# Intra-chunk decay levels of an HGRN2 layer: column halves of 64 tokens or column quarters of 32

## The chip, the core and the metric

One core of a Trainium2 chip runs the whole program, so there is one slowest core and it is this one. The metric is the device time of one execution in microseconds (us). Three executions of the kernel before took 319.0, 318.89 and 318.38 us: a median of 318.89 us. One more execution was recorded by the hardware profiler, and every duration below is from that one.

## What is computed

A decoder trunk of two layers on 256 tokens of width 1024, all in fp32: first an attention layer (three branches, not touched here), then an HGRN2 layer, a gated linear recurrence with 8 heads of 128 key and 128 value channels. The HGRN2 layer in the reference, cut to what matters:

```python
q = silu(q_raw); f = lb + (1 - lb) * sigmoid(f_raw); k = 1 - f; logf = log(f)
def step(state, inp):                      # chunks of tokens, in order
    b = cumsum(lfc, axis=2)
    o_inter = einsum('bhtk,bhkv->bhtv', qc * exp(b), state)
    decay = exp(where(causal, b[t] - b[s], -inf))
    att = einsum('bhtk,bhsk,bhtsk->bhts', qc, kc, decay)
    o = o_inter + einsum('bhts,bhsv->bhtv', att, vc)
```

For each head, token t weighs token s at or before it by the sum over key channels of q(t) k(s) times the product of the forget gates f between them. Then come a norm per head, a gate silu(z), the output projection and the final norm.

## The kernel before, in words

The program is written by hand for five engines; a string of letters (`ORDER`, then `H_ORDER` for the second layer) fixes the order of steps on TensorE, and each other engine walks through the same list and does its own part of a step when it comes to it. Every step owns one of 8 PSUM banks. `filled` semaphores tell that TensorE has filled a bank, `drained` semaphores (`taken` in the code) that it has been emptied.

The attention weights of the HGRN2 layer are built without the reference's chunk loop, by levels. The 256 tokens are two chunks c of 128, the 8 heads two groups hh of 4. `LEVELS` is 1, 2, 4, 8, 16, 32, 64: at level s, a block of 2s tokens gets its lower-left part, the second s tokens attending to the first s. Between two levels DVE multiplies q and k in place by the gate products that move their reference point (`decay`, line 1164, one call for each hh); so a level needs the `decay` before it, and that `decay` must wait until both chunks' matmuls of the level before have read q and k. The steps are `("lev", lv, hh, c)`, with lv 0 and 2 to 7, four steps for each lv in the banks 4 to 7:

- lv 0: DVE makes products q*k of equal and of neighbouring tokens (`products`, lines 1167 to 1184, tile `prod`); TensorE sums them over the channels with a stationary matrix of ones (tile `one_cols`, 64 columns, so the sums land on 64 rows at once), a call for each half e of the chunk. DVE masks the sums with a folded identity (line 1421) and puts in the neighbours (line 1427).
- lv 2 to 6 (s = 2 to 32): for each of 4 heads and each half e of 64 tokens one call: the half's 64 keys are stationary and land on the half's 64 rows, the 32 later queries of its blocks stream. The two halves use the two column halves of the array. Results go into `attd` (64 columns for each head, the two halves of the chunk side by side on rows): lv 2, 3 and 4 by DVE with a predicated copy (line 1433), lv 5 and 6 (`RECT_LV`) by ACT with plain copies of rectangles (line 1006). After lv 6 ACT copies the two halves from `attd` into `attn`, the 128 by 128 matrix (line 1013).
- lv 7 (s = 64): one call for each head, 64 stationary keys, 64 queries; ACT copies into `attn` (line 1018).

fp32 calls run as two passes, each with a load of the stationary columns (LDWEIGHTS) and a MATMUL; all matmuls are recorded at the helper's line 589. Between the level steps TensorE works through slices of the gate projection z (tile names `w_hi`, `w_lo`, `h_hi`, `h_lo`; six matmuls of 512 columns a slice). The order there is, with l for a level step and z for a slice: zz llll zz llll zz llll z llll z llll z llll zz llll z oo z, where the seven groups llll are lv 0, 2, 3, 4, 5, 6, 7, and `oo` are the outputs of chunk 0, `("o", 0, hh)`: attn times v. `o` waits for ACT's copy of lv 7 of its own hh and for all of ACT's copies into the halves of `attn` (`halves_set`). Two more pieces of work stand on DVE among the levels: pairs of `w_lo` (line 1105, the low part of split weights), one pair after lv 0 and one after lv 2. GpSimd zeroes the part of `attn` that no copy writes (line 1544) after lv 0.

Of the kernel before, what the change touches and what calls it, by code (L numbers as in the profile page):

```python
# [21 lines left out]
P = 128  # L22
# [3 lines left out]
TT = S // P  # L26
# [4 lines left out]
HH = 8  # L31
# [45 lines left out]
PROD_W = HD + HD // 2  # L77
PROD_LAG = (5, 2)
RECT_LV = (LAST_LV - 2, LAST_LV - 1)
# [153 lines left out]
def program(nc, t_in, out):  # L233
    with ExitStack() as ctx:
# [17 lines left out]
        one_cols = sb("one_cols", [P, HD])  # L252
# [6 lines left out]
        l_mask = sb("l_mask", [P, len(LEVELS) - 1, HD], U8)  # L259
# [61 lines left out]
        prod = sb("prod", [P, 2, 2 * TT, 4 * PROD_W], F32, pr)  # L321
# [8 lines left out]
        attd = y_hg[:, 1].rearrange("p (t h q) -> p t h q", t=TT, h=HH)  # L330
# [33 lines left out]
        fold_set = sem("fold_set")  # L364
        eps_set = sem("eps_set")
# [221 lines left out]
        def _(pe):  # L587
# [18 lines left out]
            for n, (step, banks) in enumerate(SCHEDULE):  # L606
# [181 lines left out]
                elif kind == "lev":  # L788
                    _, lv, hh, c = step
                    if lv == 0:  # L790
                        pe.wait_ge(one_cols_set, 1)
                        pe.wait_ge(prod_set, 2 * hh + 2)
                        for e in range(2):
                            rows = slice(e * HD, (e + 1) * HD)
                            m = mm(ps[rows, 0:4 * PROD_W], one_cols[:], prod[:, hh, 2 * c + e], True, True)
                        m.then_inc(filled[b], 1)
                        continue
                    pe.wait_ge(qk_up, 2 * (lv - 2) + hh + 1)
                    for j in range(4):
# [18 lines left out]
                elif kind == "o":  # L818
                    _, c, hh = step
                    wait_taken(pe, ("lev", LAST_LV, hh, c))  # L820
                    pe.wait_ge(halves_set, 8)
# [32 lines left out]
        def _(act):  # L854
# [33 lines left out]
            for n, (step, _) in enumerate(SCHEDULE):  # L888
                kind, key = step[0], bank_key(step)
                if LAST.get(key) == n:  # L890
# [105 lines left out]
                    elif kind == "lev" and step[1] in RECT_LV:  # L996
                        _, lv, hh, c = step
                        s = LEVELS[lv - 1]
                        wait_full(act, key)
                        wait_taken(act, ("lev", RECT_LV[0] - 1, hh, c))  # L1000
                        for at in range(0, P, 2 * s):
                            rows = slice(at, at + s)
                            col = at % HD
                            dst = attd[rows, c, 4 * hh:4 * hh + 4, col + s:col + 2 * s]
                            src = ps[rows, 0:2 * HD].rearrange("p (h t) -> p h t", h=4)[:, :, col // 2:col // 2 + s]
                            m = nc.scalar.activation(dst, src, ACT.Copy)
                        m.then_inc(taken(key), 1)
                        for e in range(2 * (lv == RECT_LV[-1])):
                            if e == 0:
                                wait_taken(act, key)  # L1010
                                act.wait_ge(attn_zero, 1)
                            rows = slice(e * HD, (e + 1) * HD)
                            nc.scalar.activation(attn[rows, c, 4 * hh:4 * hh + 4, rows], attd[rows, c, 4 * hh:4 * hh + 4],
                                                 ACT.Copy).then_inc(halves_set, 1)
                    elif kind == "lev" and step[1] == LAST_LV:
                        _, lv, hh, c = step
                        wait_full(act, key)
                        nc.scalar.activation(attn[0:HD, c, 4 * hh:4 * hh + 4, HD:P],
                                             ps[0:HD, 0:4 * HD].rearrange("p (h t) -> p h t", h=4), ACT.Copy).then_inc(taken(key), 1)
# [19 lines left out]
                    if key == ("pb", V_F0, 0):  # L1039
                        act.wait_ge(levels_in, 16)  # L1040
                        for e in range(2):
                            rows = slice(e * HD, (e + 1) * HD)
                            nc.scalar.activation(l_mask[rows], l_land[rows, 0:len(LEVELS) - 1, rows], ACT.Copy).then_inc(masks_cast, 1)
# [42 lines left out]
        def _(dve):  # L1086
# [79 lines left out]
            def products(hh):  # L1166
# [5 lines left out]
                dve.wait_ge(masks_cast, 2)  # L1172
                same = prod[:, hh, :, 0:4 * HD].rearrange("p b (h t) -> p b h t", h=4)
                halves = lambda ap: ap[:, hs].rearrange("p h (b t) -> p b h t", t=HD)
                V.tensor_tensor(same, halves(kb), halves(qa), ALU.mult).then_inc(prod_set, 1)
# [3 lines left out]
                near = prod[:, hh, :, 4 * HD:4 * PROD_W].rearrange("p b (h n) -> p b h n", h=4)  # L1179
                pair = lambda ap: ap[:, hs].rearrange("p h (b n u) -> p b h n u", n=HD // 2, u=2)  # L1180
# [32 lines left out]
            for n, (step, _) in enumerate(SCHEDULE):  # L1213
                kind, key = step[0], bank_key(step)
                if LAST.get(key) == n:
# [199 lines left out]
                    elif kind == "lev":  # L1415
# [4 lines left out]
                        if lv == 0:  # L1420
                            V.tensor_tensor(dst, ps[:, 0:4 * HD].rearrange("p (h t) -> p h t", h=4), bc(fold[:], 4, 1),
                                            ALU.mult).then_inc(diag_put, 1)
                            dve.wait_ge(masks_cast, 2)
# [192 lines left out]
```

## Time and profile before

| | before |
|---|---|
| median of three executions | 318.89 us (318.38 to 319.0) |
| span of the profiled execution | 316.8 us |
| time of the executions outside that span | about 2.1 us (318.89 - 316.8) |
| TensorE (PE) busy | 307.6 us, 97% of the span |
| VectorE (DVE) busy | 240.4 us, 76% |
| ScalarE (ACT) busy | 183.8 us, 58% |
| GpSimd (POOL) busy | 47.0 us, 15% |

The times in the rows below count from the start of the span. The profile gives no device time for the profiled execution besides its span; the difference of 2.1 us lies before the program's first and after its last instruction. A matmul counts as busy until its modelled end, and matmuls overlap, so a busy share of 97% says that TensorE hardly stood still, not that it ran at its peak. The name `bank` is any PSUM bank.

### The profile page before, as it was taken

What the parts mean: (1) busy time and instruction counts of PE and PEld (TensorE: products, weight loads), DVE (VectorE), ACT (ScalarE), POOL (GpSimd) and SP (SyncE); (2) the same over time, 40 slices, a digit from 0 to 9 for tenths busy, and PEclk for the clock granted to TensorE, in tenths of its full rate; (3) what the DMA queues carried; (4) which work ended last, traced back from release to release, by engine and by line L of the source; (5) the groups of instructions that cost most, each with busy time, mean ns of one, the idle gap of its engine ahead of it and who ended that gap; (6) DMA issues with size and microseconds to landing.
All of it is one profiled execution on the core that took longest, in us unless ns stands there. A gap on an engine that the chain in (4) does not pass through costs nothing.

```text
span 316.8 us, 5853 instructions
## 1 busy us (share of the span) xinstructions
PE 307.6 (97%) x2228; PEld 262.8 (83%) x2228; DVE 240.4 (76%) x423; ACT 183.8 (58%) x387; POOL 47.0 (15%) x51
## 2 busy tenths in 40 slices
PE   7999999999999999999999999999999989999993
PEld 5899788878899788877788889999997768888882
DVE  3969987899799878988748824477878997498941
ACT  4885262467794775866545744775264307897432
POOL 1003003031412341656000100000000100222000
PEclk9999999999999999999999999999999999999998
DMA  7999894756604800160270984374915233002011
GB/s 226 398 383 356 275 371 149 240 228 139 128 2 92 177 0 2 24 241 2 72 263 6 357 290 155 115 260 134 336 69 173 94 129 142 1 2 66 2 66 66
DMA packets 27819, 49.34 MB, mean 156 GB/s; under 512 B 2376, under 2 KB 6736, under 8 KB 27792
## 3 DMA queue, kind: packets, MB, share of 16 engines
q1 hardware_dynamic: 24896, 44.32, 43.0%
q10 hardware_dynamic: 2384, 2.63, 2.5%
q0 software_dynamic: 512, 2.03, 1.9%
q8 instruction: 18, 0.29, 0.4%
q14 instruction: 9, 0.07, 0.1%
HBM read 47.92 MB, written 1.05 MB: 155 GB/s over the span
## 4 chain that ended last, share of the span: by engine, by line
PE 78%; DVE 15%; issue 3%; DMA 2%; ACT 1%; SPq 0%; DVEq 0%; ACTq 0%
PE bank L589 73%; DVE w_lo L1105 3%; PE bank L768 2%; DVE nmax L1353 2%; DMA x_res<-in_x 2%; DVE qk L1164 1%; DVE prob_t L1365 1%; PE bank L633 1%; PE bank L691 1%; ACT prob L974 1%; DVE y_hg L1433 1%; DVE zT L1309 1%; PE bank L835 1%; DVE y_hg L1427 0%; DVE q L1280 0%
## 5 line engine op out<-in xcount | busy, mean ns | idle before, releaser
L1105 DVE TENSOR_TENSOR w_lo<-raw,w_hi 128x1024 fp32r<-128x1024 f32 (+1 forms) x80 | 86.8, 1138 | 19.3 <-ACT w_hi L865 19.3
L865 ACT ACTIVATE w_hi<-raw 128x1024 fp32r<-128x1024 f32 (+1 forms) x80 | 72.6, 966 | 15.7 <-PE bank L589 12.4
L589 PE MATMUL bank<-w_hi,h_hi 128*128 128x512 f32 x192 | 78.0, 406 | 0.0
L589 PE MATMUL bank<-w_hi,h_lo 128*128 128x512 f32 x192 | 75.1, 391 | 0.0
L589 PE MATMUL bank<-w_lo,h_hi 128*128 128x512 f32 x192 | 74.9, 390 | 0.0
L589 PE MATMUL bank<-h_hi,w_hi 128*128 128x256 f32 x224 | 64.7, 289 | 0.0
L589 PE MATMUL bank<-h_hi,w_lo 128*128 128x256 f32 x224 | 63.4, 283 | 0.0
L589 PE MATMUL bank<-h_lo,w_hi 128*128 128x256 f32 x224 | 63.4, 283 | 0.0
L589 PEld LDWEIGHTS bank<-h_lo,w_hi 128*128 128x128 f32 x224 | 42.9, 192 | 0.3
L589 PEld LDWEIGHTS bank<-h_hi,w_hi 128*128 128x128 f32 x224 | 43.0, 192 | 0.2
L589 PEld LDWEIGHTS bank<-h_hi,w_lo 128*128 128x128 f32 x224 | 42.9, 192 | 0.0
L589 PEld LDWEIGHTS bank<-w_hi,h_lo 128*128 128x128 f32 x192 | 36.0, 188 | 7.7
L589 PEld LDWEIGHTS bank<-w_hi,h_hi 128*128 128x128 f32 x192 | 36.2, 188 | 7.6 <-issue 1.0
L589 PEld LDWEIGHTS bank<-w_lo,h_hi 128*128 128x128 f32 x192 | 36.2, 188 | 6.5
L974 ACT ACTIVATE prob<-bank,nmax 128x128 f32<-128x128 f32 (+1 forms) x64 | 26.2, 421 | 15.3 <-DVE nmax L1353 12.2
L502 POOL TENSOR_TENSOR prob<-prob,scl 128x512 f32<-128x512 f32 x24 | 26.7, 1114 | 39.2 <-DVE scl L1136 19.8
L1164 DVE TENSOR_TENSOR qk<-qk,ft 128x1024 f32<-128x1024 f32 x12 | 14.5, 1229 | 4.9 <-PE bank L589 4.9
L1353 DVE TENSOR_REDUCE nmax<-bank 128x2 f32<-128x512 f32 (+1 forms) x24 | 16.4, 682 | 0.9 <-PE bank L589 0.8
L589 PEld LDWEIGHTS bank<-qk 128*64 128x64 f32 (+1 forms) x368 | 13.9, 140 | 3.7 <-issue 3.6
L589 PE MATMUL bank<-k,q 128*128 128x256 f32 x96 | 16.3, 296 | 0.0
L589 PE MATMUL bank<-qk 128*64 128x32 f32 (+2 forms) x368 | 14.7, 226 | 1.3 <-DVE qk L1164 1.3
L768 PE MATMUL bank<-ident,prob 128*128 128x128 f32 x96 | 14.2, 275 | 0.0
(207 smaller groups left out, 400.4 us busy)
## 6 DMA issues: line engine op xcount, KB each, us to landing
raw<-in_hg SPq DMA_DIRECT2D x16, 1024.0 KB, 7.0
raw<-in_nsa SPq DMA_DIRECT2D x10, 1024.0 KB, 7.6
raw<-in_nsa_out SPq DMA_DIRECT2D x8, 512.0 KB, 8.3
raw<-in_hg_out SPq DMA_DIRECT2D x4, 1024.0 KB, 6.2
raw<-in_nsa SPq DMA_DIRECT2D x2, 1120.0 KB, 7.4
raw<-in_nsa SPq DMA_DIRECT2D x8, 256.0 KB, 5.8
w<-in_w1k SPq DMA_DIRECT2D x2, 1024.0 KB, 12.8
w<-in_w1v ACTq DMA_DIRECT2D x2, 1024.0 KB, 6.8
```

What stands on the lines that cost most here:

```text
L502: nc.gpsimd.tensor_tensor(v(pb_), v(pb_), bc(scl[:, it, 0:nb], 512 // nb, 2), ALU.mult).then_inc(scaled, 1)
L589: return nc.tensor.matmul(o, lhsT, rhs, start=start, stop=stop, skip_group_check=True)
L633: m = nc.tensor.transpose(ps[:, j * P:(j + 1) * P], src[:, c:c + P], ident[:])
L691: m = nc.tensor.transpose(ps[:, c * P:(c + 1) * P], rp[:, 2 + j % 2, c * P:(c + 1) * P], ident[:])
L768: m = nc.tensor.transpose(ps[:, c * P:(c + 1) * P], probs[:, prob_slot(it), c * P:(c + 1) * P], ident[:])
L835: m = nc.tensor.transpose(ps[:, j * P:(j + 1) * P], y_hg[:, c, col:col + P], ident[:])
L865: m = nc.scalar.activation(dst, src, ACT.Copy)
L974: m = nc.scalar.activation(probs[:, prob_slot(it), c * w:(c + 1) * w], ps[:, c * w:(c + 1) * w], ACT.Exp, bias=nmax[:, it, c:c + 1], accum ...
L1105: m = V.tensor_tensor(lo, src, hi.bitcast(F32), ALU.subtract)
L1164: V.tensor_tensor(both, both, factor, ALU.mult).then_inc(qk_up, 1)
L1309: V.tensor_tensor(both(z_rows(Z_GROUPS.index(key))), both(ps[:]), bc(rs_row, 2, 1), ALU.mult).then_inc(z_scaled, 1)
L1353: V.tensor_reduce(nmax[:, it, 0:nb], ps[:].rearrange("p (a b) -> p a b", a=nb), AX.X, ALU.max, negate=True).then_inc(rowmax, 1)
```

## The change

The unit of the levels up to s = 16 is a quarter of 32 tokens in place of a half of 64. `QR` is 32 and `NQR` is 4.

- lv 0: 4 calls in place of 2 for each step, each with 32 columns of ones and 192 streamed columns in place of 64 and 384. `prod` is laid out by quarters. DVE's mask and copy handle half as many elements a row, with a new folded identity `fold_q` of 32 columns that DVE makes earlier.
- lv 2 to 5: 16 calls in place of 8 a step, 32 stationary keys and 16 streamed queries. All four are put in by DVE's predicated copy, with 64 elements a row in place of 128: lv 5 moves from ACT to DVE.
- lv 6 (`WIDE_LV`): 8 calls with 32 stationary keys and 32 queries. ACT copies the two rectangles straight into `attn`, then the four quarters from `attd` into `attn`: 2 + 4 copies of 32 rows by 128 elements in place of 2 of 32 by 128 and 2 of 64 by 256.
- lv 7: 8 calls of 32 keys and 64 queries over all four column quarters in place of 4 calls of 64 keys on one column half; ACT needs 2 copies of 64 by 128 a step in place of 1 of 64 by 256.
- GpSimd zeroes all of `attn` (128x2048 in place of 128x1024); ACT casts the masks in 4 pieces of 32 rows in place of 2 of 64.

```diff
-PROD_W = HD + HD // 2
+QR = 32
+NQR = P // QR
+PROD_W = QR + QR // 2
 PROD_LAG = (5, 2)
-RECT_LV = (LAST_LV - 2, LAST_LV - 1)
+WIDE_LV = LAST_LV - 1
...
-        attd = y_hg[:, 1].rearrange("p (t h q) -> p t h q", t=TT, h=HH)
+        attd = y_hg[:, 1, 0:TT * HH * QR].rearrange("p (t h q) -> p t h q", t=TT, h=HH)
...
-                        for e in range(2):
-                            rows = slice(e * HD, (e + 1) * HD)
-                            m = mm(ps[rows, 0:4 * PROD_W], one_cols[:], prod[:, hh, 2 * c + e], True, True)
+                        for qr in range(NQR):
+                            rows = slice(qr * QR, (qr + 1) * QR)
+                            m = mm(ps[rows, 0:4 * PROD_W], one_cols[:], prod[:, hh, NQR * c + qr], True, True)
...
+                    if lv == LAST_LV:
+                        for j in range(4):
+                            h = 4 * hh + j
+                            for part in range(2):
+                                qr = 2 * (j % 2) + part
+                                o = ps[qr * QR:(qr + 1) * QR, j // 2 * HD:(j // 2 + 1) * HD]
+                                m = mm(o, kb[:, h, c * P + part * QR:c * P + (part + 1) * QR], qa[:, h, c * P + HD:(c + 1) * P], True, True)
...
-                        if lv == LAST_LV:
-                            m = mm(ps[0:HD, j * HD:(j + 1) * HD], kb[:, h, c * P:c * P + HD], qa[:, h, c * P + HD:(c + 1) * P], True, True)
+                        if lv == WIDE_LV:
+                            for e in range(2):
+                                at = c * P + e * HD
+                                o = ps[e * HD:e * HD + QR, j * QR:(j + 1) * QR]
+                                m = mm(o, kb[:, h, at:at + QR], qa[:, h, at + QR:at + HD], True, True)
                             continue
-                        for e in range(2):
-                            half = slice(c * P + e * HD, c * P + (e + 1) * HD)
-                            rows = slice(e * HD, (e + 1) * HD)
-                            s = LEVELS[lv - 1]
-                            o = ps[rows, j * HD // 2:(j + 1) * HD // 2].rearrange("p (b s) -> p b s", s=s)
-                            m = mm(o, kb[:, h, half], later(qa[:, h, half], s), True, True)
+                        s = LEVELS[lv - 1]
+                        for qr in range(NQR):
+                            quarter = slice(c * P + qr * QR, c * P + (qr + 1) * QR)
+                            rows = slice(qr * QR, (qr + 1) * QR)
+                            o = ps[rows, j * QR // 2:(j + 1) * QR // 2].rearrange("p (b s) -> p b s", s=s)
+                            m = mm(o, kb[:, h, quarter], later(qa[:, h, quarter], s), True, True)
...
-                    elif kind == "lev" and step[1] in RECT_LV:
+                    elif kind == "lev" and step[1] == WIDE_LV:
...
                         wait_full(act, key)
-                        wait_taken(act, ("lev", RECT_LV[0] - 1, hh, c))
...
+                        act.wait_ge(attn_zero, 1)
+                        for e in range(2):
+                            rows = slice(e * HD, e * HD + QR)
+                            m = nc.scalar.activation(attn[rows, c, hs4, e * HD + QR:(e + 1) * HD],
+                                                     ps[rows, 0:4 * QR].rearrange("p (h t) -> p h t", h=4), ACT.Copy)
                         m.then_inc(taken(key), 1)
...
+                        wait_taken(act, ("lev", lv - 1, hh, c))
+                        for qr in range(NQR):
+                            rows = slice(qr * QR, (qr + 1) * QR)
+                            nc.scalar.activation(attn[rows, c, hs4, rows], attd[rows, c, hs4], ACT.Copy).then_inc(halves_set, 1)
...
+                        for odd in range(2):
+                            rows = slice(odd * HD, (odd + 1) * HD)
+                            dst = attn[0:HD, c, 4 * hh:4 * hh + 4, HD:P].rearrange("p (h u) t -> p u h t", u=2)[:, odd]
+                            m = nc.scalar.activation(dst, ps[rows, 0:2 * HD].rearrange("p (h t) -> p h t", h=2), ACT.Copy)
...
-                            V.tensor_tensor(dst, ps[:, 0:4 * HD].rearrange("p (h t) -> p h t", h=4), bc(fold[:], 4, 1),
+                            dve.wait_ge(fold_q_set, 1)
+                            V.tensor_tensor(dst, ps[:, 0:4 * QR].rearrange("p (h t) -> p h t", h=4), bc(fold_q[:], 4, 1),
...
-                        elif lv < RECT_LV[0]:
+                        elif lv < WIDE_LV:
...
-                            src = ps[:, 0:2 * HD].rearrange("p (h b s) -> p h b s", h=4, s=s)
+                            src = ps[:, 0:2 * QR].rearrange("p (h b s) -> p h b s", h=4, s=s)
...
-                        GP.memset(attn[:, :, :, 0:HD], 0.0).then_inc(attn_zero, 1)
+                        GP.memset(attn[:], 0.0).then_inc(attn_zero, 1)
```

DVE from the last copies of lv 3 to the first `decay` past lv 5 (`bank4` to `bank7` are the four steps of a level, sizes are rows by elements), before:

```order
L1433 COPY_PREDICATED y_hg<-l_mask,bank4 128x16x8
L1433 COPY_PREDICATED y_hg<-l_mask,bank5 128x16x8
L1164 TENSOR_TENSOR qk<-qk,ft 128x2x64x8
L1433 COPY_PREDICATED y_hg<-l_mask,bank6 128x16x8
L1433 COPY_PREDICATED y_hg<-l_mask,bank7 128x16x8
L1164 TENSOR_TENSOR qk<-qk,ft 128x2x64x8
L1164 TENSOR_TENSOR qk<-qk,ft 128x2x32x16 x2
```

and in the changed kernel:

```order
L1449 COPY_PREDICATED y_hg<-l_mask,bank4 128x8x8
L1449 COPY_PREDICATED y_hg<-l_mask,bank5 128x8x8
L1179 TENSOR_TENSOR qk<-qk,ft 128x2x64x8
L1449 COPY_PREDICATED y_hg<-l_mask,bank6 128x8x8
L1449 COPY_PREDICATED y_hg<-l_mask,bank7 128x8x8
L1179 TENSOR_TENSOR qk<-qk,ft 128x2x64x8
L1449 COPY_PREDICATED y_hg<-l_mask,bank4 128x4x16
L1449 COPY_PREDICATED y_hg<-l_mask,bank5 128x4x16
L1179 TENSOR_TENSOR qk<-qk,ft 128x2x32x16
```

The copies of lv 4 are half as wide, and copies of lv 5 stand ahead of each of its two `decay` calls, where DVE had none.

ACT at lv 6 and lv 7, one step of lv 6 and the first of lv 7, before:

```order
L1006 ACTIVATE y_hg<-bank7 32x4x32
L1006 ACTIVATE y_hg<-bank7 32x4x32
L1013 ACTIVATE attn<-y_hg 64x4x64
L1013 ACTIVATE attn<-y_hg 64x4x64
L1018 ACTIVATE attn<-bank4 64x4x64
```

and in the changed kernel:

```order
L1020 ACTIVATE attn<-bank7 32x4x32
L1020 ACTIVATE attn<-bank7 32x4x32
L1026 ACTIVATE attn<-y_hg 32x4x32
L1026 ACTIVATE attn<-y_hg 32x4x32 x3
L1033 ACTIVATE attn<-bank4 64x2x64
L1033 ACTIVATE attn<-bank4 64x2x64
```

A step of lv 6 has six copies in place of four and a step of lv 7 two in place of one; the 16 copies of lv 5 ahead of them are gone from ACT.

## Rows read from the trace of the kernel before

**Rows 1.** Page: the span, TensorE's busy time, its granted clock in 40 slices.
```profile
span 316.8 us, 5853 instructions
...
PE 307.6 (97%) x2228; PEld 262.8 (83%) x2228; DVE 240.4 (76%) x423; ACT 183.8 (58%) x387; POOL 47.0 (15%) x51
...
PEclk9999999999999999999999999999999999999998
```
**Rows 2.** Chain that ended last, in time: start us, us, engine, tile, line.
```profile
178.22 62.06 PE bank L589 x453
...
241.41 1.24 DVE prod L1175
...
243.93 0.70 DVE prod L1181
...
258.93 1.14 DVE qk L1164
...
260.20 24.15 PE bank L589 x278
```
**Rows 3.** Timeline of TensorE, level stage: start us, us, engine, line [idle before].
```profile
243.36 2.92 PE L589 MATMUL bank<-prod,one_cols 128*64 128x384 f32 x16
249.15 2.06 PE L589 MATMUL bank<-qk 128*64 128x32 f32 x64
...
258.67 1.12 PE L589 MATMUL bank<-qk 128*64 128x32 f32 x32 [0.94 <-DVE qk L1164]
260.20 1.12 PE L589 MATMUL bank<-qk 128*64 128x32 f32 x32 [0.40 <-DVE qk L1164]
262.84 2.06 PE L589 MATMUL bank<-qk 128*64 128x32 f32 x64
266.42 2.23 PE L589 MATMUL bank<-qk 128*64 128x32 f32 x64
271.53 2.08 PE L589 MATMUL bank<-qk 128*64 128x64 f32 x32
...
274.81 2.05 PEld L589 LDWEIGHTS bank<-v_hg,attn 128*128 128x128 f32 x16
```
**Rows 4.** Calls on column quarters elsewhere: timeline of two windows; groups by form (busy us, mean ns).
```profile
86.07 1.06 PE L589 MATMUL bank<-q,kc_t 128*32 128x512 f32 x8
...
86.07 0.64 PE L589 MATMUL bank<-q,kc_t 128*32 128x512 f32 x4
...
86.07 0.16 PEld L589 LDWEIGHTS bank<-q,kc_t 128*32 128x32 f32 x8
...
L589 PE MATMUL bank<-q,kc_t 128*32 128x512 f32 x16 | 2.1, 604 | 0.0
...
L589 PEld LDWEIGHTS bank<-qk 128*64 128x64 f32 x352 | 11.9, 138 | 3.7 <-issue 3.6
...
L589 PEld LDWEIGHTS bank<-q,kc_t 128*32 128x32 f32 x16 | 0.3, 108 | 0.3
```
**Rows 5.** DVE: groups by form, and two lines of its timeline at lv 3.
```profile
L1421 DVE TENSOR_TENSOR y_hg<-bank,fold 128x256 f32<-128x256 f32 x4 | 1.8, 441 | 0.0
...
L1314 DVE TENSOR_TENSOR kcr<-bank,rope_c 128x64 f32<-128x64 f32 x1 | 0.2, 225 | 0.0
...
258.44 0.49 DVE L1433 COPY_PREDICATED y_hg<-l_mask,bank 128x128 f32<-128x128 uint8 x2
258.83 1.22 DVE L1164 TENSOR_TENSOR qk<-qk,ft 128x1024 f32<-128x1024 f32 x1
```
**Rows 6.** Timeline of ACT: the copies of one step of lv 6.
```profile
268.74 0.55 ACT L1006 ACTIVATE y_hg<-bank 32x128 f32<-32x128 f32 x2
269.32 0.86 ACT L1013 ACTIVATE attn<-y_hg 64x256 f32<-64x256 f32 x2
```
**Rows 7.** Timeline of DVE and TensorE, where the output projection begins.
```profile
286.15 1.29 DVE L1236 TENSOR_TENSOR h_lo<-bank,h_hi 128x512 fp32r<-128x512 f32 x2
...
288.55 0.48 PE L589 MATMUL bank<-w_hi,h_hi 128*128 128x512 f32 x1
```

More of the change, by code:

```diff
@@ L251, in program @@
         fold = sb("fold", [P, HD])
-        one_cols = sb("one_cols", [P, HD])
+        fold_q = sb("fold_q", [P, QR])
+        one_cols = sb("one_cols", [P, QR])
         ident_b = sb("ident_b", [P, P], BF16)
@@ L320, in program @@
         pr = ExitStack()
-        prod = sb("prod", [P, 2, 2 * TT, 4 * PROD_W], F32, pr)
+        prod = sb("prod", [P, 2, NQR * TT, 4 * PROD_W], F32, pr)
         pr.close()
@@ L364, in program @@
         fold_set = sem("fold_set")
+        fold_q_set = sem("fold_q_set")
         eps_set = sem("eps_set")
@@ L820, in _ @@
                     wait_taken(pe, ("lev", LAST_LV, hh, c))
-                    pe.wait_ge(halves_set, 8)
+                    pe.wait_ge(halves_set, 4 * NQR)
                     if c == 1:
@@ L995, in _ @@
                         nc.scalar.activation(z_hg[:, t, (u - V_Z0) * UW:(u - V_Z0 + 1) * UW], ps[:], ACT.Silu).then_inc(taken(key), 1)
-                    elif kind == "lev" and step[1] in RECT_LV:
+                    elif kind == "lev" and step[1] == WIDE_LV:
                         _, lv, hh, c = step
-                        s = LEVELS[lv - 1]
+                        hs4 = slice(4 * hh, 4 * hh + 4)
                         wait_full(act, key)
-                        wait_taken(act, ("lev", RECT_LV[0] - 1, hh, c))
[L1001 to L1006, printed above, removed]
-                        m.then_inc(taken(key), 1)
[L1008 to L1014, printed above, removed]
+                        act.wait_ge(attn_zero, 1)
[3 more added lines that the diff above has]
+                                                     ps[rows, 0:4 * QR].rearrange("p (h t) -> p h t", h=4), ACT.Copy)
+                        m.then_inc(taken(key), 1)
+                        wait_taken(act, ("lev", lv - 1, hh, c))
+                        for qr in range(NQR):
+                            rows = slice(qr * QR, (qr + 1) * QR)
+                            nc.scalar.activation(attn[rows, c, hs4, rows], attd[rows, c, hs4], ACT.Copy).then_inc(halves_set, 1)
                     elif kind == "lev" and step[1] == LAST_LV:
@@ L1017, in _ @@
                         wait_full(act, key)
-                        nc.scalar.activation(attn[0:HD, c, 4 * hh:4 * hh + 4, HD:P],
-                                             ps[0:HD, 0:4 * HD].rearrange("p (h t) -> p h t", h=4), ACT.Copy).then_inc(taken(key), 1)
+                        for odd in range(2):
+                            rows = slice(odd * HD, (odd + 1) * HD)
+                            dst = attn[0:HD, c, 4 * hh:4 * hh + 4, HD:P].rearrange("p (h u) t -> p u h t", u=2)[:, odd]
+                            m = nc.scalar.activation(dst, ps[rows, 0:2 * HD].rearrange("p (h t) -> p h t", h=2), ACT.Copy)
+                        m.then_inc(taken(key), 1)
                     elif kind == "cross":
@@ L1040, in _ @@
                         act.wait_ge(levels_in, 16)
-                        for e in range(2):
-                            rows = slice(e * HD, (e + 1) * HD)
-                            nc.scalar.activation(l_mask[rows], l_land[rows, 0:len(LEVELS) - 1, rows], ACT.Copy).then_inc(masks_cast, 1)
+                        for qr in range(NQR):
+                            rows = slice(qr * QR, (qr + 1) * QR)
+                            nc.scalar.activation(l_mask[rows], l_land[rows, 0:len(LEVELS) - 2, rows], ACT.Copy).then_inc(masks_cast, 1)
                     if key == ("pa", U_O1, 0):
@@ L1171, in products @@
                 dve.wait_ge(k_lin, hh + 1)
[L1172 to L1175, printed above, removed]
+                dve.wait_ge(masks_cast, NQR)
+                same = prod[:, hh, :, 0:4 * QR].rearrange("p b (h t) -> p b h t", h=4)
+                quarters = lambda ap: ap[:, hs].rearrange("p h (b t) -> p b h t", t=QR)
+                V.tensor_tensor(same, quarters(kb), quarters(qa), ALU.mult).then_inc(prod_set, 1)
                 dve.wait_ge(prod_set, 2 * hh + 1)
@@ L1178, in products @@
                 dve.wait_ge(q_f, hh + 1)
-                near = prod[:, hh, :, 4 * HD:4 * PROD_W].rearrange("p b (h n) -> p b h n", h=4)
-                pair = lambda ap: ap[:, hs].rearrange("p h (b n u) -> p b h n u", n=HD // 2, u=2)
+                near = prod[:, hh, :, 4 * QR:4 * PROD_W].rearrange("p b (h n) -> p b h n", h=4)
+                pair = lambda ap: ap[:, hs].rearrange("p h (b n u) -> p b h n u", n=QR // 2, u=2)
                 V.tensor_tensor(near, pair(kb)[:, :, :, :, 0], pair(qa)[:, :, :, :, 1], ALU.mult).then_inc(prod_set, 1)
@@ L1464, in _ @@
                     if key == ("pa", V_V1, 1):
+                        dve.wait_ge(fold_set, 1)
+                        V.tensor_tensor(fold_q[:], fold[:, 0:QR], fold[:, QR:HD], ALU.add).then_inc(fold_q_set, 1)
                         dve.wait_ge(lb_e, 1)
```

10 lines of the change are left out of this document (6 added, 4 removed).

## The prediction

> **What bounds the kernel now.** I read the page first. TensorE is busy for 307.6 of 316.8 us at nearly full granted clock [rows 1], so the end is normally set by the matmul stream, and work taken off TensorE pays only where TensorE is not waiting for somebody. The chain in time says where that is [rows 2]: TensorE carries it alone up to 241.41, then DVE does (products, decays) until the second half of lv 4 starts at 260.20, and then TensorE again. TensorE's timeline shows the same from its side [rows 3]: its waits in the stage are 0.94 and 0.40 us, both in lv 4 and both for `decay`. So three stretches count: the DVE-bound one up to lv 4, the TensorE-bound one from lv 4 to `o`, and, as the change makes ACT's share larger, whatever ACT does ahead of `o`. All sums are made against the profiled execution; the median is its span plus 2.1 us, and a difference in the span is taken as the same difference in the median. A measurement here can tell about 0.2%, 0.64 us, from no change.
>
> **The new price of a pass.** A level of lv 2 takes 64 passes in 2.06 us, the last of which is itself 0.22 [rows 3, 4]: (2.06 - 0.22) / 63 = 29 ns a pass. Two column halves run side by side, so a round of two takes 58 ns. In lv 7 one stream with 64 streamed columns also takes (2.08 - 0.22) / 31 = 60 ns a pass [rows 3], though it streams twice as much: the load of 64 stationary columns is likelier than streaming to set the 58. A load takes 138 ns for 64 columns and 108 for 32 [rows 4], 30 ns per 32 columns, which makes 64 columns about 58 to 60 and 32 columns about 30. Calls on quarters stand in the attention layer: eight passes of 604 ns are done in 1.06 us, so four run at once; the first four begin within 0.64 - 0.60 = 0.04 us, and eight loads of 108 ns lie within 0.16, 7 ns apart [rows 4]. Four starts then cost at least 28 ns. I take 32 ns for a round of four quarters; the bounds are 29 (half of 58) and 58 (no gain). A level of lv 2 to 5 has 128 passes, 32 rounds: 1.02 us in place of 1.87.
>
> **Stretch 1, DVE to lv 4.** The lv 0 operation on 256 elements a row takes 441 ns, one on 64 takes 225 [rows 5]: 1.125 ns an element. Half the width saves 128 x 1.125 = 0.144 us, four times: 0.58. The predicated copies lose 64 elements, 0.07 each: four of lv 0 0.29, eight of lv 2 and lv 3 0.56. All lie on DVE's chain: 1.43 us. The lv 4 pair before the second `decay` belongs to the next stretch. So lv 4's second half starts at 260.20 - 1.43 = 258.77. What TensorE saves before it (lv 0 has 384 columns, 16 passes in 2.92 us [rows 3], and would save some 0.65 in the half that doesn't wait for `prod`; lv 2 and lv 3 0.85 each) ends in longer waits for `decay`: 1.5 to 1.9 us where there are 0.94.
>
> **Stretch 2, lv 4 to lv 6.** From 260.20 to 262.84 is 2.64 us; half a level is 0.42 shorter, so lv 5 starts at 258.77 + 2.22 = 260.99. Its second half needs the second `decay` after lv 4. DVE now: two copies 0.26 (0.39 start to start for two [rows 5], less 0.07 each) and 1.14 start to start for the `decay` [rows 2], twice, from about 258.6: the second `decay` ends at 261.5, and lv 5's second half starts at 261.6, some 0.1 late. From lv 5 to lv 6 3.58 us pass now; the second half's own burst (0.51) and the slice remain, so lv 6 starts at 261.6 + 2.23 = 263.84 in place of 266.42. The four copies of lv 5 that come to DVE (0.13 each) lie ahead of the two `decay` calls before lv 6. From lv 5's first fill these end at about 263.2 and 264.6: the first in time, the second some 0.2 later than lv 6's second half could start. ACT, which needs that half's banks only near 268.3 (next part), covers it; without that cover 0.2 would be lost.
>
> **Stretch 3, lv 6 to `o`: ACT takes over.** Before, a step's four copies take 2 x 0.28 + 2 x 0.43 = 1.42, with gaps 1.46 from step to step (268.74 to 270.20 in the same view) [rows 6]. Now there are two of 0.28 and four of 32 rows by 128 elements from SBUF. No row has that copy. Its bounds are 0.28 (same size, from PSUM) and 0.43 (twice the elements, 64 rows, from SBUF); I take 0.33, nearer the row of the same size: 0.56 + 1.32 + 0.1 of gaps = 1.98 a step, 7.92 for four. The first bank of lv 6 is full about 0.5 after lv 6 starts (a step of 16 passes at 29 ns). Then lv 7's first step, now two copies (0.56 for the pair): `o` can start at 263.84 + 0.5 + 7.92 + 0.56 + 0.07 = 272.9. Before, it started at 274.81 [rows 3]. Gain 1.9; the second output step needs ACT's third pair of lv 7 and loses 0.1: 1.8. TensorE alone would be ready near 270.9, a gain of 3.9; what ACT adds eats half of it. That ACT is rid of lv 5 (16 copies) helps it to be free when lv 6 comes, not after.
>
> A rule speaks to this: the Trainium skill, "TensorEngine Tiling (Array Packing)", section "PSUM Bottleneck", says that tiling speeds up TensorE but not the emptying of PSUM, which can become the bottleneck. By it the gain is what ACT leaves, which is also where the sum above arrives.
>
> **Behind `o`.** DVE ends a pair there at 286.15 + 1.29 = 287.44, and the output projection begins at 288.55 [rows 7], so 1.1 us of slack lie between DVE and TensorE. The rest is TensorE's stream, and 1.8 carries through. Nothing for the other edits: making `fold_q` and the finer mask casts (long before, where ACT and DVE wait), and GpSimd's zeroing, about 1.9 us in place of 0.95 from 246.4, first needed by ACT at 264.
>
> **Sum.** 318.89 - 1.8 = **317.1 us**. With the copy between 0.30 and 0.37 (16 x 0.03 less, 16 x 0.04 more) and the round up to 40 ns (0.26 a level, in two halves of levels behind 258.77) its own range is 316.6 to 318.0.
>
> **Rivals.**
> - *ACT is cheaper.* If the copy costs 0.28, ACT saves 16 x 0.05 = 0.8, and DVE may give a little more: 315.4 to 316.3. For it: the same size takes 0.28 from PSUM [rows 6]. Against it: the SBUF copy in the same rows, 0.43.
> - *Quarters do not halve the round.* It stays at 58 ns in lv 2 to 5. Then lv 4 and lv 5 give nothing back, and of stretch 1 remain 1.43: lv 6 starts at 264.99, `o` at 274.05; gain 0.7, 318.2. For it: no row shows short passes on four quarters. Against it: the load's 30 ns per 32 columns [rows 4].
> - *The small copies cost what the large ones do*, 0.43. ACT needs 16 x 0.10 = 1.6 more, `o` starts at 274.5, gain 0.1 to 0.2: 318.8, no change. For it: copies of few elements may be mostly fixed cost; 0.28 and 0.43 bound how far.
> - *Slower: one pass after another.* If passes start 29 ns apart whatever their width, 128 of them take 3.74 us, 1.87 more in each of four levels. Without its two waits (1.34) and with the 0.65 of lv 0, TensorE could bring lv 6 to 264.43; plus 4 x 1.87 it is 271.91, `o` follows 9.05 later as in the sum, at 280.96 in place of 274.81: 6.1 slower, 325.0. It decides from `o` later than 274.81, lv 6 later than 265.76: 1.33 / 4 = 0.33 more a level, 2.20 us, 17 ns a start. For it: 29 ns is what lv 2 to 6 show. Against it: the 7 ns between quarter starts [rows 4].
>
> The Trainium skill, "TensorE: Matmul & The Clock Gate", section "Wait — 56ns, not 53.3ns?", says that matmuls never start less than about 25 ns apart, however little they stream. By it a level would take 128 x 25 = 3.2 us (an estimate from that page), and the slower rival would come in at about 322.9 (4 x 1.33 on the 264.43). The trace speaks against its holding across column quarters: 7 ns there.
>
> **How the numbers follow.** The forecast has 0.55, cheaper ACT 0.12, no halving 0.16, dear copies 0.08, the slower rival 0.09. Faster by over 0.2% (below 318.25) are the forecast, cheaper ACT and some of the third case, whose 318.2 sits on the line: 0.72. Same: the rest of it, the dear copies and the forecast's tail: 0.17. Slower: 0.11, the rival and a little for what I can't see. The range has 315.4 at its low end (cheaper ACT) and reaches 319.4, past the dear copies by 0.6; it leaves out the slower rival.
>
> **What would show it.** In the profile after: 128 passes of lv 4 or 5 in about 1.2 us; lv 4's second half near 258.8, still released by `decay`; lv 6 near 263.8; six ACT copies a step in about 2.0 us, the quarter copies 0.33 each; `o` near 272.9, released by ACT. Wrong would be bursts over 1.9 us, DVE gone from the chain before lv 4, `o` released by TensorE's own stream, or a granted clock that falls in the longer waits (up to 1.9 us against 0.94 at full clock now): that alone could undo the gain.

## The result and the profile after

The changed kernel takes 324.71 us (324.21 to 324.92, four executions) where the kernel before takes 318.63 in the same session: a ratio of 1.018 (95% interval 1.017 to 1.020), 6 us slower. The forecast was 317.1. The profiled execution has a span of 322.5 us, 5.7 more than before [rows 1], and the page shows a stretch in the level stage, the 6, in which TensorE's clock was not granted in full (the 8 at the end stood there before):

```profile
span 322.5 us, 6462 instructions
...
PE 304.3 (94%) x2532; PEld 259.4 (80%) x2532; DVE 239.0 (74%) x428; ACT 182.9 (57%) x385; POOL 47.7 (15%) x51
...
PEclk9999999999999999999999999999999996999998
...
q8 instruction: 20, 0.33, 0.4%
```

TensorE has 304 matmul passes more than before and as many more loads, and is busy for less time: the passes are cheap. The chain of waits over the stage (start us, us, what) says what replaced them; "issue" is time in which no semaphore holds the engine.

```profile
256.49 0.27 DVE y_hg L1449 x2
256.76 1.14 DVE qk L1179
257.89 0.14 issue
258.03 2.48 PE bank L593 x56
260.51 2.92 issue
263.43 0.78 PE bank L593 x50
...
265.73 1.70 issue
267.43 3.50 PE bank L593 x22
...
281.53 3.55 PE bank L593 x23
```

Up to 258.03 it reads as forecast: DVE, then TensorE at lv 4's second half. Then come 2.92 us of nothing, and 1.70 us of it again. The second stop is longer than the chain says, 2.68 us: the chain puts its first part down to a DVE copy that ends at 265.73, but TensorE's wait there is on a bank that it had already been let past at 263.98, so no semaphore held it. TensorE's timeline shows where the two stops lie, to be held against [rows 3]:

```profile
243.11 0.86 PE L593 MATMUL bank<-prod,one_cols 128*32 128x192 f32 x16
244.52 0.86 PE L593 MATMUL bank<-prod,one_cols 128*32 128x192 f32 x16 [0.55 <-DVE prod L1196]
248.27 1.41 PE L593 MATMUL bank<-qk 128*32 128x16 f32 x128
252.56 1.34 PE L593 MATMUL bank<-qk 128*32 128x16 f32 x128
256.63 0.83 PE L593 MATMUL bank<-qk 128*32 128x16 f32 x64 [0.97 <-DVE qk L1179]
258.03 0.73 PE L593 MATMUL bank<-qk 128*32 128x16 f32 x64 [0.57 <-DVE qk L1179]
...
260.28 0.23 PE L593 MATMUL bank<-qk 128*32 128x16 f32 x2
263.43 1.32 PE L593 MATMUL bank<-qk 128*32 128x16 f32 x126 [2.92 <-issue]
267.43 0.76 PE L593 MATMUL bank<-w_hi,h_hi 128*128 128x512 f32 x1 [2.68 <-issue]
268.00 0.63 PE L593 MATMUL bank<-w_lo,h_hi 128*128 128x512 f32 x1
...
270.26 1.80 PE L593 MATMUL bank<-qk 128*32 128x32 f32 x64
...
279.21 1.13 PE L593 MATMUL bank<-v_hg,attn 128*128 128x128 f32 x8
281.53 1.16 PE L593 MATMUL bank<-v_hg,attn 128*128 128x128 f32 x8 [1.18 <-ACT z_hg L1012]
```

A level of 128 passes takes 1.34 to 1.41 us, near the 1.2 that the prediction named. But lv 5 does two passes at 260.28 and stops; it goes on at 263.43, runs the other 126 in 1.32 us and stops again, and the slice behind it starts at 267.43, with matmuls of 0.63 us that took 0.39 elsewhere. The same stretch by windows (us; for each engine busy time and count; PEclk, the granted clock, is the third number from the end):

```profile
256.00:260.28 4.28, 3.08 (x135) 2.47 (x135) 4.28 (x10) 0.00 (x0) 0.00 (x0) 1.00 0.89 318
260.28:263.43 3.15, 0.23 (x3) 0.13 (x2) 0.40 (x1) 0.60 (x1) 0.00 (x0) 1.00 0.65 241
263.43:264.75 1.32, 1.32 (x126) 1.22 (x126) 0.75 (x3) 0.00 (x0) 0.00 (x0) 1.00 0.06 14
264.75:267.43 2.68, 0.00 (x1) 0.03 (x1) 2.24 (x4) 0.00 (x0) 0.00 (x0) 0.53 0.00 0
267.43:270.26 2.83, 2.83 (x6) 1.79 (x6) 0.00 (x0) 0.00 (x0) 0.00 (x0) 0.50 0.00 0
```

Between the two stops lie 126 loads, 126 matmuls and 4 waits on semaphores: 256 instructions. In the second stop all engines but DVE stand still, and the granted clock averages 0.53; in the slice behind it it is 0.50, 1.2 GHz; ahead of its fall TensorE had stood still for 2.92 us, done 1.32 us of quarter passes and stood still again. What the DMA queues did, in four windows (256.8 to 261.1, 261.1 to 262.2, 262.2 to 264.5, 264.5 to 266.0; queue, packets, MB, share of 16 engines):

```profile
q1 hardware_dynamic: 819, 1.64, 99.1%
...
q1 hardware_dynamic: 185, 0.36, 87.4%
q8 instruction: 1, 0.02, 5.8%
...
q1 hardware_dynamic: 25, 0.04, 6.1%
...
q8 instruction: 1, 0.02, 5.2%
```

DVE and ACT are as forecast. DVE's lv 0 operation takes 0.28 us (0.30 forecast), and from a pair of predicated copies of lv 3 to the `decay` behind it 0.26 us pass, the value taken; ACT's six copies of a step 0.55 + 1.31 = 1.9 us, so a quarter copy costs 0.33, the value taken:

```profile
270.95 0.55 ACT L1020 ACTIVATE attn<-bank 32x128 f32<-32x128 f32 x2 [9.97 <-PE bank L593]
271.52 1.31 ACT L1026 ACTIVATE attn<-y_hg 32x128 f32<-32x128 f32 x4
...
278.56 2.29 ACT L1033 ACTIVATE attn<-bank 64x128 f32<-64x128 f32 x8
280.88 0.60 ACT L1012 ACTIVATE z_hg<-bank 128x512 f32<-128x512 f32 x1
```

### The profile page after: what moved, and what is told of

The parts are those of the page before. It is cut to its first block, busy times and chain, and to the rows that moved or that the text cites. A ratio compares the mean times of both kernels' runs of the same rounds, so it can differ in the third digit from the quotient of the medians.

```text
span 322.5 us, 6462 instructions
## 1 busy us (share of the span) xinstructions
PE 304.3 (94%) x2532; PEld 259.4 (80%) x2532; DVE 239.0 (74%) x428; ACT 182.9 (57%) x385; POOL 47.7 (15%) x51
## 4 chain that ended last, share of the span: by engine, by line
PE 73%; DVE 14%; issue 5%; ACT 4%; DMA 2%; SPq 1%; DVEq 0%; ACTq 0%
PE bank L593 68%; DVE w_lo L1120 3%; PE bank L772 2%; DMA x_res<-in_x 2%; DVE nmax L1368 2%; ACT attn L1026 2%; DVE prob_t L1380 1%; DVE qk L1179 1%; PE bank L695 1%; PE bank L637 1%; ACT prob L991 1%; ACT attn L1020 1%; ACT attn L1033 1%; DVE zT L1324 1%; DVE y_hg L1449 1%
## 5 line engine op out<-in xcount | busy, mean ns | idle before, releaser
L593 PEld LDWEIGHTS bank<-qk 128*32 128x32 f32 (+1 forms) x656 | 9.9, 116 | 8.8 <-issue 7.1
L593 PE MATMUL bank<-qk 128*32 128x16 f32 (+3 forms) x656 | 10.9, 196 | 5.9 <-issue 2.9
```

The lines of the kernel that those rows point to most:

```text
L593: return nc.tensor.matmul(o, lhsT, rhs, start=start, stop=stop, skip_group_check=True)
```

## Experiments

Edits are to the changed kernel where the row does not name the kernel before. The late load is e2's edit: the load of the output weights starts when lv 6 is filled. Ratios are to the kernel before on the same chip, with 95% intervals.

| run | edit | us | ratio |
|---|---|---|---|
| e1 | 64 dummy instructions at the start | 324.55 | 1.017 (1.016 to 1.019) |
| e2 | late load | 320.53 | 1.006 (1.004 to 1.008) |
| e3 | both | 320.76 | 1.006 (1.004 to 1.008) |
| e4 | half of lv 5's calls left out | 322.06 | 1.009 (1.006 to 1.011) |
| e5 | late load, DVE copies the quarters | 317.98 | 0.998 (0.995 to 1.000) |
| e6 | e5, one slice of z earlier | 315.91 | 0.991 (0.989 to 0.993) |
| e7 | late load, dummy matmuls in waits | 319.22 | 1.003 (1.001 to 1.005) |
| e8 | e6, lv 7 as before | 316.45 | 0.993 (0.991 to 0.995) |
| e9 | kernel before, calls of lv 4, 5 twice | 322.68 | 1.013 (1.011 to 1.014) |
| e10 | kernel before with e6's edits | 317.18 | 0.996 (0.995 to 0.998) |
| e11 | e6, 128 dummy instructions at the start | 314.28 | 0.987 (0.986 to 0.989) |

### e1: the borders of the code packets moved

```diff
+                    if step[1] == 0:
+                        for i in range(16):
+                            qr = slice(i % NQR * QR, (i % NQR + 1) * QR)
+                            mm(bank[0][qr, 0:16], rp[:, 0, 0:QR], rp[:, 0, 0:16], True, True)
```

> 16 tiny dummy calls (64 TensorE instructions) at the start of the program, where TensorE waits for the input; nothing in the level stage is changed. lv 6 starts near 265.5 in place of 270.26, time 319.5 (318.5 to 320.5). Theory B (the wait belongs to lv 5's quarter calls themselves, a dependency or a hazard of lv 5): the stall stays at lv 5's second pass with its 2.9 us, lv 6 stays at 270.3, time 324.7 to 325.4.

TensorE's timeline of e1:

```profile
257.01 0.73 PE L593 MATMUL bank<-qk 128*32 128x16 f32 x64
258.25 0.53 PE L593 MATMUL bank<-qk 128*32 128x16 f32 x40 [0.50 <-DVE qk L1183]
263.60 0.52 PE L593 MATMUL bank<-qk 128*32 128x16 f32 x24 [4.83 <-issue]
```

The stop has moved from lv 5's second pass to behind pass 40 of lv 4's second half. From there to the old place lie 24 passes, a slice of six matmuls and two passes, each of load and matmul: 48 + 12 + 4 = 64 instructions, the number added. The stage's own code is unchanged, so the stop belongs to a place in the code stream and not to lv 5 (theory B fails). The size was missed: 4.83 us where 2.4 were expected. The border ahead also moved, into lv 3, where TensorE stopped for 0.82 us (it goes on at 255.18); the load begins at 256.4, and the next packet ran only from 261.23. Moving the borders alone gained nothing while the load was there.

### e2 and e3: the load out of the way

```diff
+                if u == V_O1:
+                    wait_full(sp, ("lev", WIDE_LV, 1, 1))
```

> The load of the last output weights (2 MB) waits until lv 6 is filled; all else as in the changed kernel. Theory A: the code packet asked for at 256.7 is in by about 260.5; the first stall (2.92 us) shrinks to under 0.4, the second, which is the 3.8 us from asking to use, stays with about 2.2 us. lv 6 starts near 265.8, time 320.2 (319.4 to 321.0). Theory C (code supply, but the load has no part in it, the rate of 256 instructions in some 3.8 us alone): both stalls stay, 324.7. Theory B: as C.

TensorE's timeline of e2:

```profile
259.93 0.63 PE L595 MATMUL bank<-w_hi,h_lo 128*128 128x512 f32 x1
...
261.77 1.63 PE L595 MATMUL bank<-qk 128*32 128x16 f32 x128
264.32 0.47 PE L595 MATMUL bank<-w_hi,h_hi 128*128 128x512 f32 x1 [0.93 <-issue]
...
265.87 1.21 PE L595 MATMUL bank<-qk 128*32 128x32 f32 x64
```

The first stop is gone, the second is 0.93, lv 6 starts at 265.87 (265.8 expected) and the time is 320.53 (320.2 expected): theory A; C, by which the load has no part, is refuted. The packet for lv 5 now starts 1.15 us behind the border before it (257.15 to 258.30), where it was 4.30 in the changed kernel (256.81 to 261.11). But the second stop is smaller than expected and something else has taken the rest: the slice between lv 4 and lv 5 runs at half clock, 0.63 us a matmul, and its lv 5 starts 1.5 us later than in the changed kernel (0.4 of it were lost ahead of lv 2). Another 2.7 us slice at half clock follows lv 7, where TensorE waits 1.47 us for ACT. So a second cause was open: the clock.

> Both edits. Theory A: one stall is left, about 1.0 us in lv 5's second half (border passed at 258.5, packet usable at 262.2); lv 6 starts near 264.1, outputs near 273.1, time 317.3 (316.7 to 318.0), which is what was predicted blind for the change. Theory B: 324.7 to 325.4.

e3 has the diffs of e1 and e2. 320.76: four stops of 0.15, 1.09, 1.80 and 0.17 us are left, in lv 2 to 5. The sizes failed: the stops end 1.5, 5.5, 5.1 and 4.0 us behind the border before, not 3.8 each, and the places where the borders fell now were worse ones.

### e4: fewer instructions

```diff
-                        for qr in range(NQR):
+                        for qr in range(0, NQR, 2 if lv == WIDE_LV - 1 else 1):
```

> lv 5 leaves out the calls of quarters 1 and 3 (64 of its 128 passes, 128 instructions); the output lacks their part. Theory A: the first stall stays at lv 5's second pass, as nothing ahead of it is changed, about 2.9 us; the second disappears, as the next border now falls into lv 6, some 3.8 us after the first; lv 6 starts near 265.8, time 319.8 (318.8 to 320.8). A theory by which each pass of a quarter call costs more than a burst shows: 64 passes at 11 to 29 ns, 0.7 to 1.9 us less than the changed kernel, 322.8 to 324.0, with the second stall still there.

The first stop stands at lv 5's second pass with 2.92 us and the second is gone, as expected. The time is 322.06, 2.3 above the expectation and outside both ranges: after the stop the rest of lv 5 and the slice run at half clock (granted 0.55 to 0.60 from 264 to 268), and lv 6 starts at 267.90.

### e7: long matmuls in the waits

```diff
+                    if lv == 4 and c == 0:
+                        for _ in range(4 - 2 * hh):
+                            mm(ps[:], h_hi[:, 0, 0:P], h_hi[:, 0:2].rearrange("p k s -> p (k s)"), True, True)
```

> The late load, and six dummy matmuls of 512 columns (12 TensorE instructions) in the two waits ahead of lv 4's halves. Theory of the clock: TensorE's granted clock stays at 1.00 from 258 to 263, the slice between lv 4 and lv 5 takes 1.4 in place of 2.7 us; lv 6 starts up to 1.2 us earlier, less what the code packet at lv 5's end then takes back: 319.6 (319.0 to 320.3). Rival, the slow slice belongs to something else than the waits (code, quarter calls as such): clock still near 0.5 there, 320.5 or a little more.

Windows of e2, then of e7 (columns as above):

```profile
258.00:260.00 2.00, 1.61 (x67) 1.42 (x68) 2.00 (x7) 0.00 (x0) 0.00 (x0) 0.81 0.05 12
260.00:262.00 2.00, 2.00 (x21) 1.15 (x23) 1.04 (x1) 0.13 (x1) 0.00 (x0) 0.50 0.03 8
```

```profile
258.00:260.00 2.00, 2.00 (x70) 1.55 (x66) 2.00 (x5) 0.00 (x0) 0.00 (x0) 1.00 0.02 4
260.00:262.00 2.00, 1.43 (x124) 1.23 (x124) 1.90 (x4) 0.60 (x1) 0.00 (x0) 1.00 0.03 8
```

In this execution, with matmuls of 512 columns in the waits, the clock stays at 1.00, although TensorE still stops for 1.40 us for code in lv 5. lv 6 starts at 264.63, 1.24 earlier than in e2 (0.41 of it gained ahead of lv 2), and the time is 319.22, as the theory expected. The dummies cost no time, since TensorE was waiting. But that they hold the clock up is not shown. e5 is the same program as e2 up to lv 6, its waits unfilled too, and there the clock held through lv 5 and fell only in a stop of 2.40. And over all executions the mean granted clock is the same with and without the dummies: 0.992 in nine executions of e2 (0.987 to 0.999, 319.3 to 322.4 us) and 0.992 in ten of e7 (0.988 to 0.998, 318.6 to 321.0 us). When the clock falls differs from one execution to the next, and what e7's 1.3 us come from stays open.

### e5, e6, e8: what holds the outputs

e5: DVE copies the quarters into `attn` behind its last `decay` of lv 6, for all 8 heads at once, and ACT doesn't.

```diff
-                            nc.scalar.activation(attn[rows, c, hs4, rows], attd[rows, c, hs4], ACT.Copy).then_inc(halves_set, 1)
...
+                        if step == ("lev", WIDE_LV, 1, 1):
+                            dve.wait_ge(attn_zero, 1)
+                            for c2 in range(TT):
...
+                                    V.tensor_copy(attn[rows, c2, :, rows], attd[rows, c2]).then_inc(halves_set, 1)
```

> The late load, and DVE in place of ACT copies the quarters into attn behind its last decay of lv 6, 8 copies of 32 by 256 in place of 16 of 32 by 128. Theory: with the code stalls shortened ACT's six copies a step set the start of the outputs (9.95 us behind lv 6's start in the late-load run), as forecast blind. Outputs then start about 6.9 us behind lv 6's start, TensorE's wait of 1.47 inside lv 7 goes, and with it the half clock behind it: 2.3 us less than the late load alone, 318.2 (317.4 to 319.0). Rival, ACT does not hold the outputs, TensorE's own stream at half clock does: 320.5, no change.

317.98. Outputs start (matmul) 273.77 - 267.17 = 6.6 us behind lv 6, where it was 9.95 in e2 and 8.95 in the changed kernel: ACT's copies did hold them, as the prediction had it.

e6: the slice, in `H_ORDER`, cut to the stage:

```diff
-zzllllzzllllzzllllzllllzllllzllllzzllllzoo
+zzllllzzllllzzllllzzllllzllllzllllzllllzoo
```

> As the run before it, and one slice of z moved from ahead of lv 7 to ahead of lv 4, into TensorE's waits for decay (0.97 and 0.58). Theory: the granted clock falls to half behind these light stretches; with the slice in them it stays up through lv 5, the slice between lv 4 and lv 5 takes 1.4 in place of 2.7, and 1.4 us of slice is off the path: 316.5 (315.5 to 317.8). Rival, the code packet for the end of lv 5 is what holds lv 6, so that a slice more ahead of it and a faster lv 5 only lengthen the wait for it: within 0.5 of the run before it.

315.91, 2.1 less than e5 and within the theory's range; the rival fails. The reason is not the expected one in full: the wait ahead of lv 4's first half is gone and the second is 0.34, but two stops for code (1.63 and 0.30) remain and the clock still falls to 0.50 behind the first. What is shown is the worth of the slice's place; the clock's part of the theory failed.

e8, on e6, with ACT's single copy of the kernel before:

```diff
-                            for part in range(2):
-                                qr = 2 * (j % 2) + part
...
+                            m = mm(ps[0:HD, j * HD:(j + 1) * HD], kb[:, h, c * P:c * P + HD], qa[:, h, c * P + HD:(c + 1) * P], True, True)
```

> As e6, with lv 7 as in the kernel before (4 calls a step on one column half, one ACT copy of 64 by 256; 64 TensorE instructions and 4 ACT copies fewer). If ACT's copies of lv 7 still hold the outputs: up to 1.1 us less than e6, 315.5. If TensorE's stream does: lv 7 takes 2.1 in place of 0.9, up to 1.2 more, 317.6.

316.45, 0.5 above e6 and between the two expectations, with executions that overlap (315.95 to 317.2 against 315.68 to 316.12). TensorE's lv 7 takes 2.08 us against 1.36, and in neither trace does TensorE wait for ACT in the stage: relieved by DVE, ACT no longer holds the outputs. What the 0.5 us are made of stays open, as the second stop for code was 1.03 us here and 0.30 in e6. Up to lv 7 the two are one program, and both stop for 1.6 us behind lv 4; yet the clock fell to 0.50 in e6 and stayed at 1.00 in e8.

### e9 and e10: the kernel before

```diff
-                            m = mm(o, kb[:, h, half], later(qa[:, h, half], s), True, True)
+                            for _ in range(2 if lv in (4, 5) else 1):
+                                m = mm(o, kb[:, h, half], later(qa[:, h, half], s), True, True)
```

> The kernel before, with each call of lv 4 and lv 5 issued twice (the same result twice; 128 passes a level as in the changed kernel, but on column halves of 64 keys). Passes alone: 2 levels by 1.87 us more on TensorE, less what the waits for decay take up: lv 6 starts near 269.3 in place of 266.4, time 321.7 (321.0 to 322.4), and no idle time of TensorE inside a level that no engine ends. Theory of the code supply: 256 instructions more in the stage and the load of weights on the queues at the same time, so a stall like the changed kernel's appears without any quarter call, some 2.5 us inside lv 5: lv 6 near 271.8, time 324.3 (323 to 325).

TensorE's timeline of e9:

```profile
264.03 0.77 PE L589 MATMUL bank<-qk 128*64 128x32 f32 x18
265.31 3.46 PE L589 MATMUL bank<-qk 128*64 128x32 f32 x110 [0.52 <-issue]
```

A stop for code appears in the kernel before, without any quarter call, behind a packet that waited for the load until 262.90. It is shorter than expected (0.52 us, not 2.5): the load was nearly done. The time, 322.68, lies between the two expectations, so this run shows that the stop needs no quarters, and not its size.

e10 has the three edits of e6 on the kernel before: the diffs of e2 and of the order, and for the halves

```diff
+                                for e in range(2):
+                                    rows = slice(e * HD, (e + 1) * HD)
+                                    V.tensor_copy(attn[rows, c2, :, rows], attd[rows, c2]).then_inc(halves_set, 1)
```

> The kernel before with the three edits of e6 that have nothing to do with quarters: the late load, a slice of z from ahead of lv 7 to ahead of lv 4, and the copies of the halves into attn by DVE behind its last decay of lv 6 (4 of 64 by 512) in place of ACT. If e6's gain is theirs alone: 315.9, as e6. If quarters have a part in it: lv 4's second half still waits for DVE until 260.2, one slice (1.4 us) goes off the path behind it: 317.4 (316.9 to 318.2).

317.18, as expected of quarters having a part: of e6's 2.7 us, 1.4 come with edits that have nothing to do with quarters, and 1.3 with quarters. lv 4 starts its first half at 258.60 in e10 and its second without a wait that the timeline shows; in e6 at 256.87.

### e11: the borders moved where nothing is in the way

```diff
-                        for i in range(16):
+                        for i in range(32):
```

This is e1's edit with 32 calls, on e6.

> e6 with 32 tiny dummy calls (128 instructions) at the start of the program. Theory: the stalls of e6 (1.63 in the slice after lv 4, 0.30 in lv 5) move 128 instructions back, into lv 5's middle and lv 6, with some 1.4 us in all; 315.5 (315.0 to 316.6). Nothing of the code supply: 315.9, stalls where they were.

TensorE's timeline of e11:

```profile
257.54 1.48 PE L595 MATMUL bank<-qk 128*32 128x16 f32 x128
...
260.55 0.69 PE L595 MATMUL bank<-qk 128*32 128x16 f32 x58
261.94 0.85 PE L595 MATMUL bank<-qk 128*32 128x16 f32 x70 [0.70 <-issue]
...
270.03 2.08 PE L595 MATMUL bank<-v_hg,attn 128*128 128x128 f32 x16
```

The stop is in lv 5's middle with 0.70 us, one of 0.38 stands in lv 2 and one of 0.16 in lv 6, 1.2 in all where 1.4 were expected. 314.28 us, 0.987 of the kernel before and 1.6 less than e6 (1.3 by the two ratios, which take account of the two chips), by instructions that compute nothing. It is 0.7 below the low end of the range: the granted clock is 1.00 in every window of 2 us from 254 to 276, which the expectation did not count on. It is the fastest version found, and it beats both kernels.

## Why the prediction was wrong

The step that failed is "The new price of a pass", where 128 passes of a level were priced by their burst alone. The burst was nearly right; that each pass is two instructions which must have arrived was in no term, and no rival had it. In the sum it is Stretch 2 that lost the time: from lv 5 to lv 6 2.85 us were forecast (260.99 to 263.84), and 9.98 passed, 2.92 and 2.68 of them in stops for code. By the steps:

- **Price of a pass.** 1.34 us a level against the 1.2 named as the sign; without the last pass of 0.18, (1.34 - 0.18) / 31 = 37 ns a round of four, for 32. That is 9 ns a pass. The slower rival's 29 ns are refuted, and its 325.0 lies next to the result by accident. The Trainium skill, "TensorE: Matmul & The Clock Gate", section "Wait — 56ns, not 53.3ns?", gives 25 ns as the least distance between the starts of two matmuls. For calls on different column quarters that does not hold here: 9 ns.
- **Stretch 1.** lv 4's second half starts at 258.03, 2.17 earlier than before; products began 0.25 earlier, so 1.9 for the 1.43 forecast, still released by `decay`. Right, somewhat small. The wait for `decay` ahead of the first half stayed at 0.97 where 1.5 to 1.9 were forecast.
- **Stretch 2.** lv 5 starts at 260.28 (260.99 forecast). lv 6 starts at 270.26 where 263.84 was forecast, 6.4 later: 263.43 - 260.33 = 3.1 for the first stop, 2.7 for the second, 2.83 - 1.59 = 1.2 for the slice at half clock (1.59 is the slice between lv 4 and lv 5 at full clock, 258.69 to 260.28), 7.0 in all, less the 0.7 by which lv 5 was ahead. The granted clock was named as a risk, but only for waits, and without a price.
- **Stretch 3.** Outputs start 8.95 behind lv 6, 9.05 forecast, with the copy at 0.33 as taken. The second output step loses 1.2 and not 0.1: its bank is the one that ACT's copy of z empties, and that stands behind all eight copies of lv 7 on ACT (280.88 in the rows).
- **Behind `o`.** 279.2 in place of 274.8, 4.4, and 1.2 at the second step make 5.6 of the 5.7 us of the span.

The trace of before held a hint in [rows 3]: lv 6 took 2.23 us for the 64 passes that take 2.06 in lv 2, 3 and 5. There, too, a packet had waited behind the load; it ran from 264.18 to 265.45, and TensorE paused 0.15 us at 266.7. The DMA windows of the kernel before, 259.4 to 264.1 and 264.1 to 265.5:

```profile
q1 hardware_dynamic: 941, 1.87, 102.6%
...
q8 instruction: 1, 0.02, 5.7%
```

With 128 instructions a level it came 0.15 us late, with 256 it came 2.92 us late. What stays open: when exactly a packet is asked for. Between lv 2 and lv 6 it started from 1.1 us before to 4.0 us behind TensorE's first instruction past the border without a load on the queues, and 3.6 to 6.1 us behind it under the load of output weights (the two kernels, e1, e4, e9); the expectations of e1, e3 and e9 missed by that. Also open is which executions lose the clock, and why.

## What to carry to other kernels

## What the runs showed of the hardware

- Stops of 0.15 to 4.83 us in which no semaphore holds TensorE. With the waits on semaphores counted, they lie exactly 256 instructions or a multiple of that apart in the two kernels and all experiments that have them, and each ends 1.3 to 1.6 us behind the end of a 16 KB packet on the code queue (263.43 behind 262.13; 267.33, where the first wait behind the stop runs, behind 265.85).
- 128 instructions that compute nothing, some 250 us earlier, made a kernel 1.6 us faster (e11 against e6).
- fp32 passes on four column quarters start 9 ns apart on the mean; two halves 29 [rows 3].
- The granted clock fell to 0.50 in e2 where TensorE had been working in short quarter passes with waits of 0.97 and 0.58 us between, and held behind the same passes and waits in e5; behind the same stop of 1.6 us it fell in e6 and held in e8.
